# Attention masks and gate on VectorE, a new unit order, and the next layer's modulation moved into the mixed stage

### What is the reference?

```python
shift_l, scale_l, gate_l = split(silu(c) @ ada_w + ada_b, 3)        # per layer, also for c_ctx
h = rms_norm(x, norm_w) * (1 + scale_l) + shift_l
p = split_proj(h @ w_in)                                             # 3104 columns
a = gla_mixer(p)       # two-way gated linear attention in chunks
b = fourier_mix(p)     # 2-D Fourier mixing
c = swa_mixer(p)       # banded attention: 128 positions either way, plus context and a sink
d = na_mixer(p)        # 8 x 16 neighbourhood attention with a bias, plus context
y = concat([a * silu(a_g), b * silu(b_g), c * silu(c_g), d * silu(d_g)]) @ w_out
x = x + gate_l * y
```

### Which lines change?

The masks of d's chunks 2 and 3 go from POOL to DVE, so that POOL has no mask left. The product with the gate goes from POOL to DVE too: the one normalizing product of line 1488 and POOL's product are replaced by four `scalar_tensor_tensor` of 64 columns each, which read PSUM and write `Y`; the semaphore of the POOL product goes, and what waited for it waits for DVE's last product. DVE takes over POOL's waits ahead of an item's first `Y`. In a slot the masks of chunks 0 to 2 come after `value` and `zc` instead of around `value`, `ok` comes before chunk 3, and `fe` after `zc`. The 8 shift and scale blocks of the second layer leave the output projection and follow the 4 gate blocks in the first layer's mixed stage, in slots 23 to 58, one each 5 slots, with the same single load buffer. The output projection uses six PSUM banks instead of five.

```diff
-NMOD = 4
+NMOD = [12, 4]
+MODSTEP = [5, 5]
...
-        t.nrm = ar.ring([128, 4, 64], F32, 2)
...
                     elif p:
-                        it.md = [(1, 0, 512, 0)]
-                        it.mp = [(k, 0, it.w[k], (k - 1) * 512) for k in range(2, len(it.banks))]
+                        it.md = [(k, 0, it.w[k], (k - 1) * 512) for k in range(1, len(it.banks))]
...
+        def mods(t):
+            nonlocal score
+            step, nq = MODSTEP[l], NMOD[l]
+            if t % step == 3 and t // step < nq:
+                put('mod', t // step)
+                score += 1
+            if t % step == 0 and 1 <= t // step <= nq:
+                put('turn', t // step - 1)
+                score += 1
+                if t // step == nq:
+                    put('gate', 0)
...
             chunk(0)
-            phase(('os', 5), ('fs', 5), ('qk', 2))
+            phase(('os', 5))
+            phase(('fs', 5))
+            phase(('qk', 2))
             chunk(1)
-            mask()
-            phase(('at', 4), ('fe', 6))
+            phase(('at', 4))
             if prev:
                 put('value', prev)
             chunk(2)
-            mask()
             if t < n or 0 <= t - 1 < n:
                 put('zc', (at(t), at(t - 1)))
-            phase(('fr', 5), ('q4', 2))
+            phase(('fe', 6))
+            mask()
+            phase(('ok', 4))
+            mask()
+            phase(('fr', 5))
+            phase(('q4', 2))
             chunk(3)
             mask()
-            phase(('ok', 4), ('y', 6))
-            mask()
...
+            phase(('y', 6))
+            mods(t)
...
-    def mod_cols(q):
+    def mod_cols(l, q):
-        return 2048 + q * 256
+        return (l, 2048 + q * 256) if q < 4 else (1, (q - 4) * 256)
...
                 if x >= 5:
-                    e.wait_ge(t.yg.sem, t.yg.at(l, last_of[x - 3] + 1))
+                    e.wait_ge(t.nm.sem, t.nm.at(l, last_of[x - 3] + 1))
...
-                if it.n >= 2:
-                    e.wait_ge(t.yg.sem, t.yg.at(l, it.n - 1))
-                e.tensor_tensor(out=v.nrm[it.n % 2], in0=ov[:, :, 0:64], in1=bc(d[:, 4:8].unsqueeze(2), [128, 4, 64]),
-                                op=ALU.mult).then_inc(t.nm.sem, 1)
+                for h in range(2):
+                    for qi in range(2):
+                        o0, y1 = (h * 2 + qi) * 66, y0 + h * 64
+                        op = e.scalar_tensor_tensor(out=v.Y[it.p % 3][:, qi, y1:y1 + 64], in0=o[:, o0:o0 + 64],
+                                                    scalar=d[:, 4 + h * 2 + qi:5 + h * 2 + qi],
+                                                    in1=v.G[pslot(it.p)][:, qi, y1:y1 + 64], op0=ALU.mult, op1=ALU.mult)
+                op.then_inc(t.nm.sem, 1)
...
+                if l == 0:
+                    e.tensor_tensor(out=self.modT[1][:, 0:16, :], in0=self.modT[1][:, 0:16, :],
+                                    in1=bc(self.abT[1][:, 0:16].unsqueeze(2), [128, 16, 2]),
+                                    op=ALU.add).then_inc(s.m_mod.sem, 1)
+                    self.dve_scale(e, 1, s.m_mod.at(0, 5))
...
-            if not last and n % 4 == 0 and n // 4 < 8:
-                q = n // 4
-                if q >= 2:
-                    e.wait_ge(s.m_mm.sem, s.m_mm.at(0, q - 1))
-                e.dma_start(out=o.mblk[q % 2], in_=self.L[1]['ada_w'][:, q * 256:(q + 1) * 256].rearrange(
-                    "(k p) c -> p k c", p=128)).then_inc(s.ld_m[q % 2].sem, 16)
...
-        banks = (0, 1, 2, 3, 6)
+        banks = (0, 1, 2, 3, 6, 7)
...
-                if not last:
-                    self.pe_outp_mod(e, i)
-        self.stage_end(e)
-
-    def pe_outp_mod(self, e, i):
```

More of the change, by code:

```diff
@@ L934, in attn_items @@
         self.ntypes.append(len({self.na_of[p] for p in qpairs if p}))
-        items, npt, nd, npl = [], 0, 0, 0
+        items, npt, nd = [], 0, 0
         for p in qpairs:
@@ L1131, in mix_moves @@
             moves.append((done[1] + 2, 'mask', 2))
-        for q in range(NMOD):
+        for q in range(NMOD[l]):
             moves.append((slot['mod', q - 1] + 1 if q else -7, 'mod', q))
@@ L1210, in sp_mix @@
                     e.wait_ge(t.qk.sem, t.qk.at(l, mods[x - 1].s + 1))
-                col = self.mod_cols(x)
-                e.dma_start(out=m.blk, in_=self.L[l]['ada_w'][:, col:col + 256].rearrange(
+                lw, col = self.mod_cols(l, x)
+                e.dma_start(out=m.blk, in_=self.L[lw]['ada_w'][:, col:col + 256].rearrange(
                     "(k p) c -> p k c", p=128)).then_inc(s.m_ld.sem, 16)
@@ L1469, in dve_mix @@
                 it = u.x
+                if it.first:
+                    self.pair_ready(e, l, it.p)
+                    k = [x.p for x in self.items[l] if x.first and x.p <= it.p and x.p % 3 == it.p % 3]
+                    if len(k) > 1:
+                        e.wait_ge(t.st[it.p % 3].sem, t.st[it.p % 3].at(l, len(k) - 1))
                 if it.n >= 4:
-                    e.wait_ge(t.yg.sem, t.yg.at(l, it.n - 3))
+                    e.wait_ge(t.nm.sem, t.nm.at(l, it.n - 3))
                 d, o = v.dn[it.n % 4], ps[4]
@@ L1563, in pool_mix @@
         e.tensor_copy(out=a.trib, in_=a.tri).then_inc(g.wx.sem, 1)
-        types = set()
         for u in self.units[l]:
-            if u.what == 'mask':
-                it = u.x
-                ty = self.na_of.get(it.p, 0)
-                for k, c0, c1, m0 in it.mp:
-                    if k != u.k:
-                        continue
-                    if ty not in types:
-                        e.wait_ge(t.mk.sem, t.mk.at(l, 5 + 4 * ty))
-                        types.add(ty)
-                    w = v.PT[(it.pt0 + k) % NPT][:, :, c0:c1]
-                    e.wait_ge(t.ex.sem, t.ex.at(l, it.s0 + k + 1))
-                    e.tensor_tensor(out=w, in0=w, in1=v.NB[ty % 2][:, 2 * it.hg:2 * it.hg + 2, m0:m0 + c1 - c0],
-                                    op=ALU.mult).then_inc(t.mp.sem, 1)
-            elif u.what == 'value':
-                it = u.x
-                if it.first:
-                    self.pair_ready(e, l, it.p)
-                    k = [x.p for x in self.items[l] if x.first and x.p <= it.p and x.p % 3 == it.p % 3]
-                    if len(k) > 1:
-                        e.wait_ge(t.st[it.p % 3].sem, t.st[it.p % 3].at(l, len(k) - 1))
-                y0 = it.hg * 128 + (0 if it.kind == 'c' else 256)
-                e.wait_ge(t.nm.sem, t.nm.at(l, it.n + 1))
-                e.tensor_tensor(out=v.Y[it.p % 3][:, :, y0:y0 + 128].rearrange("p q (h d) -> p h q d", d=64),
-                                in0=v.nrm[it.n % 2].rearrange("p (h q) d -> p h q d", q=2),
-                                in1=v.G[pslot(it.p)][:, :, y0:y0 + 128].rearrange("p q (h d) -> p h q d", d=64),
-                                op=ALU.mult).then_inc(t.yg.sem, 1)
-            elif u.what == 'zc' and u.x[0]:
+            if u.what == 'zc' and u.x[0]:
                 st = u.x[0]
@@ L1912, in act_outp @@
                          func=AF.Copy).then_inc(s.yt.sem, 1)
-            q, r = divmod(n - 3, 4)
-            if not last and r == 0 and 0 <= q < 8:
-                e.wait_ge(s.m_mm.sem, s.m_mm.at(0, q + 1))
-                if q:
-                    e.wait_ge(s.m_tp.sem, s.m_tp.at(0, q))
-                e.activation(out=o.mrow, in_=ps[7][0:2, 0:256], func=AF.Copy).then_inc(s.m_row.sem, 1)
         self.stage_end(e)
@@ L1937, in dve_outp @@
                 e.wait_ge(s.mm.sem, s.mm.at(l, b + 1))
[L1938 removed]
+                e.tensor_tensor(out=o.xo[n % 3][:, h * 512:(h + 1) * 512], in0=ps[banks[b % 6]],
                                 in1=o.xt[n % 3][:, h * 512:(h + 1) * 512], op=ALU.add).then_inc(s.add.sem, 1)
[L1940 to L1948 removed]
         self.stage_end(e)
```

70 lines of the change are left out of this document (12 added, 58 removed).

### What did one profiled run look like?

The page is one execution under the profiler, slowest core; times in us unless marked ns, Lnnn a source line. Parts: engine busy times, 40 slices in busy tenths (PEclk is TensorE's granted clock), DMA queues, the critical chain, the costliest instruction groups (busy, mean ns, idle before and its releaser), DMA issues.

```text
span 2410.1 us, 44673 instructions; the slowest of 8 cores (2383.8 to 2410.1 us)
## 1 busy us (share of the span) xinstructions
PE 1622.1 (67%) x12084; PEld 914.2 (38%) x12244; DVE 1215.0 (50%) x3168; ACT 1246.2 (52%) x2617; POOL 890.1 (37%) x1144
## 2 busy tenths in 40 slices
PE   5399999990566666562838783499977266663647
PEld 1154445540334444341623331255545133332523
DVE  0156667763355557775832221267775134564732
ACT  1476677752565666663701112577756355663511
POOL 0124444455244447775040001134452334465101
PEclk8699999995676666665669897699988577776569
DMA  8424443316432223315047767433333722213267
GB/s 279 138 79 101 115 118 98 99 62 193 128 109 65 70 69 83 83 52 163 12 164 238 254 221 267 140 93 102 103 107 121 217 66 81 76 46 80 80 195 241
DMA packets 200324, 301.64 MB, mean 125 GB/s; under 512 B 46530, under 2 KB 152516, under 8 KB 194644
## 3 DMA queue, kind: packets, MB, share of 16 engines
q1 hardware_dynamic: 179524, 225.99, 31.9%
q0 software_dynamic: 20560, 72.79, 9.2%
HBM read 209.54 MB, written 85.89 MB: 123 GB/s over the span
## 4 chain that ended last, share of the span: by engine, by line
PE 42%; DMA 16%; issue 11%; ACT 10%; DVE 9%; POOL 7%; SPq 4%; DVEq 1%; POOLq 1%; ACTq 0%; another core or an unknown queue 0%
PE psb L616 17%; PE psb L1871 6%; ACT work L1383 4%; DMA work<-Ymix 4%; DMA work<-wp 4%; POOL work L1577 4%; DMA work<-xin 3%; PE psb L1275 3%; PE psb L598 2%; PE psb L1255 1%; PE psb L1695 1%; ACT work L671 1%; PE psb L1346 1%; PE psb L1679 1%; PE psb L1854 1%
## 5 line engine op out<-in xcount | busy, mean ns | idle before, releaser
L616 PE MATMUL psb<-work 128*128 128x512 bf16 (+2 forms) x2698 | 587.5, 377 | 16.3 <-ACT work L681 13.0
L616 PEld LDWEIGHTS psb<-work 128*128 128x128 bf16 x2752 | 272.1, 99 | 317.5 <-issue 29.7
L1383 ACT ACTIVATE work<-psb 128x1024 bf16<-128x1024 f32 (+2 forms) x334 | 293.0, 898 | 92.5 <-PE psb L1255 91.4
L1275 PE MATMUL psb<-work 128*128 128x65 bf16 x2300 | 128.3, 230 | 129.3 <-POOL work L1577 113.4
L1255 PE MATMUL psb<-work 64*128 64x256 bf16 (+1 forms) x1324 | 141.0, 317 | 105.5 <-DMA work<-Gs 70.7
L1871 PE MATMUL psb<-work 128*128 128x512 bf16 x775 | 192.4, 404 | 1.7 <-issue 0.4
L1467 DVE TENSOR_TENSOR work<-work 128x512 bf16<-128x512 bf16 x144 | 92.3, 642 | 191.2 <-ACT work L1383 191.0
L1938 DVE TENSOR_TENSOR work<-psb,work 128x512 f32<-128x512 f32 x100 | 69.2, 692 | 227.1 <-PE psb L1871 227.1
L1911 ACT ACTIVATE work<-psb 128x1024 bf16<-128x1024 bf16 x50 | 51.2, 1024 | 251.6 <-PE psb L1854 251.6
L671 ACT ACTIVATE work<-psb,keep 128x128 bf16<-128x128 f32 x488 | 174.7, 444 | 2.0 <-PE psb L598 2.0
L887 POOL TENSOR_TENSOR work<-work 128x384 f32<-128x384 f32 x54 | 59.5, 1102 | 311.7 <-DVE work L810 311.6
(11 more groups left out here) (176 smaller groups left out, 3406.2 us busy)
## 6 DMA issues: line engine op xcount, KB each, us to landing
work<-xin SPq DMA_DIRECT2D x68, 512.0 KB, 5.4
work<-X SPq DMA_DIRECT2D x50, 512.0 KB, 4.5
work<-wp SPq DMA_DIRECT2D x16, 1552.0 KB, 8.8
work<-ada_w SPq DMA_DIRECT2D x24, 1024.0 KB, 8.1
X<-work POOLq DMA_DIRECT2D x34, 512.0 KB, 7.0
work<-Aqkv SPq DMA_DIRECT2D x53, 256.0 KB, 3.4
work<-Ymix SPq DMA_DIRECT2D x50, 256.0 KB, 5.0
Gs<-work POOLq DMA_DIRECT2D x12, 1024.0 KB, 5.6
```

What stands on the lines that cost most here:

```text
L616: mm = e.matmul(ps[2 + m % 4][:, 0:hi - lo], lhsT=p.hT[i % 3][:, q, :], rhs=p.W[:, q, lo:hi], start=(q == 0), stop=(q == 7))
L1275: mm = e.matmul(ps[4][:, o0:o0 + 65], lhsT=v.PT[(it.pt0 + k) % NPT][:, h, c0:c0 + 128], rhs=V[pslot(kt // 2)][:, kt % 2, hv * 66:hv * 66 + ...
L1383: e.activation(out=v.PT[b % NPT][:, :, 0:w], in_=self.ps4[:, i:i + 2, 0:w], func=AF.Exp).then_inc(t.ex.sem, 1)
```

### How fast was the old version?

| | us |
|---|---|
| three timed runs, median (lowest to highest) | 2476.37 (2407.48 to 2483.59) |
| the profiled execution, its own time | 2411.63 |
| its span on the slowest core (core 0) | 2410.1 |
| all cores' spans | 2383.8 to 2410.1 |
| mixed stage, first layer, on core 0 (from 598 to 1109) | 511 |
| output projection, first layer (from 1258 to 1474) | 216 |
| mixed stage, second layer (from 1918 to 2206) | 288 |
| output projection, second layer (from 2319 to 2404) | 85 |

### What was predicted before the run?

The first layer's mixed stage was taken as bound by waits, paced by POOL's masks. From 2411.6 us, -58 (masks and order), -12 (second layer), -35 (output projection) and +32 (modulation blocks) gave 2339 us, 3.0% less; range 2275 to 2405.

### What happened to the run time?

| | before | after |
|---|---|---|
| four timed runs, median (lowest to highest), us | 2449.02 (2407.48 to 2483.59) | 2274.2 (2261.77 to 2279.87) |
| the profiled execution, us | 2411.63 | 2272.28 |
| span of its slowest core, us | 2410.1 (core 0) | 2270.7 (core 3) |

A forecast was written before the change was run, and what follows sets the result against it.

The forecast's parts named there:

- the first rival: Whole kernel: all PE waits for masks end (-101 - 12), output projection gains 46, blocks cost 20: 2273 us; chance 0.10.
- What bounds it: First layer's mixed stage: no engine is full; the 32 masked neighbourhood items pace it, PE waiting 101.1 us for POOL's mask.
- Masks and order of units: First layer's mixed stage: 2.2 us gained for each of 14 pairs, 1.5 for each of 18, 58 us in all.
- The failed step in it: Mixed stage, DVE: mask of chunk 3 waits behind `ok` and `fr`; 2.3 us replace POOL's 4.0 in the first stretch, 3.5 in the second.
- its slower rival: Whole kernel: DVE's idle time stays because its waits are dependencies, and added work stands on top: 2466 us; chance 0.07.
- Line 1520 beside POOL: Mixed stage, DVE: the line takes 0.42 us alone, 1.85 inside POOL's mask; about 1.3 us a pair comes back.
- The rival in which DVE's masks hold POOL up: DVE's 32 masks of 0.7 us delay POOL's remaining operations, line 1596 among them: 22 us more, 2361 us; chance 0.07.
- DVE as the fullest engine: First layer's mixed stage, second stretch: DVE busy for 10.7 of a pair of 12.7 us, 84%; first stretch 9.5 of 12.1.
- The gate product: Per item on DVE: four operations take 0.8 us instead of one of 0.42, +0.4, showing only through DVE's load.
- Second layer: Second layer's mixed stage: PE's wait of 12.3 us for POOL's mask is gained, between 0 and 30.
- The modulation: Output projection -35 us without 8 blocks; first layer's mixed stage +32, at 4.0 us for each block.
- The sixth bank: Output projection: the sixth PSUM bank gains nothing, since loads are what is waited for.

### Why was the prediction right in direction and short in size?

- **The time.** The median of 2274 us lies 1 us under the stated range (2275 to 2405), and on the number of the first rival (2273). That rival's terms don't match as well as its sum: it had -81 for the first mixed stage, -12 for the second and -46 for the output projection, where -67, -29 and -41 were found, so the agreement of the sum is luck.
- **What bounds it.** Right that the first mixed stage was bound by waits and that POOL's masks were the largest of them. Taken as the whole pace of the stage it was wrong: order and masks each take 40 to 45 us off the stage when the other is in place.
- **Masks and order of units** (58 us forecast). With the modulation set aside (the run that has it back), this stage went from 510 to 427 us: 83. By the starts of the value products of d items, the first 14 pairs took 213 us before and take 164, 3.5 us less for each where 2.2 was forecast; the 17 after them took 250 and take 219, 1.8 less where 1.5 was forecast. So the miss lies mostly in the first stretch.
- **The failed step in it** is the sentence "The order puts the mask of chunk 3 behind DVE's `ok` and `fr`": the order was priced only as a delay for one mask. What it takes away was not priced: before, the mask of chunk 1 stood ahead of `at` on DVE's queue and waited for the exponential, and with it waited `at`'s product and, a slot later, `qk` behind it, for both of which PE waits. The runs priced it: 68 us for the order alone on the kernel before, 64 us when only the place of this mask is undone. The 191 us of DVE's idle time stood in the earlier trace rows, and I read only the mean durations beside it; where the prediction speaks of that idle time, in its slower rival, it puts it down to PE, while the rows name the exponential. PE's waits showed a part: its wait of 25.6 us for `at`'s product was the second largest of the stage, ahead of the 18.7 that the prediction takes as the next to matter, and stands among the rows left out of the earlier trace rows. The Trainium skill (TensorE: Matmul & The Clock Gate, section "Architectural detail: the array is 16× 32×32, not 1× 128×128") says that the queues of ScalarE and VectorE are strictly first in, first out. The trace agrees: with the mask ahead of `at` DVE is idle for 178 us ahead of masks (78.5 + 99.9), with the mask behind it for 29.
- **Line 1520 beside POOL.** Right: 0.754 us on average before, 0.474 after. The run with the masks on POOL again showed that the order alone moves that operation out of POOL's way; the run with the unused POOL operation, that POOL's work then slows masks as well. The rival in which DVE's masks hold POOL up had no effect that shows: POOL's operations got no longer (line 1596 averaged 0.499 us, its successor 0.451).
- **DVE as the fullest engine.** With the modulation back the median pair without a block takes 10.4 us in the first 14 and 12.9 after them, where 12.1 and 12.7 were forecast: short in the first half, right in the second, where DVE is the fullest engine as forecast (155 of 192 us, 81%, against 84%). In the first half ACT is fuller (153 of 191 us against DVE's 144). DVE's load of 9.5 us a pair there was not worked out in full (7.9 + 1.4 + 0.8 make 10.1, so 0.6 would have to come back); the change has 143 us over 16 pairs, 8.9, as masks cost 0.70 and 0.45 us and not 0.79 and 0.59.
- **The gate product.** Right: 0.86 us for the four, 0.8 forecast, and no effect by its place beyond the intervals.
- **Second layer** (12 us). Short, 29, and the term counted one wait, not the one that the order takes away. With the order alone the stage gains 28 us although PE still waits 12.7 us for POOL's mask; what shrinks is the wait for line 1596, which the prediction let stand because the step keeps its place: 39.6 us over the stage before, 21.1 with the order alone, 14.2 after the change (where the wait for `qk` grows from 23.9 to 36.9). Undoing the order costs 19 us, undoing the masks 4.
- **The modulation.** Both terms had the right sign. The output projection gained 41 (35 forecast). A block cost 2.0 to 2.4 us and not 4.0, although it still stands for 3.56 us in the chain shown: the part that the other engines make up for was taken too small. The sum of the two is about 22 us by the stages and 18 by the ratios, where 3 was forecast. The sixth bank wasn't tried by itself.
- **Shown but unsettled.** Parts undone one at a time (37, 0, 59 and 18 us) make 114 of 142 us. The rest is within the intervals, or belongs to pairs of parts; no run tells which. Nor does one tell how much of the first half's gain comes by way of the clock, which rose there from 0.71 to 0.87.

### What carries over to other kernels?

On an engine that works strictly in order, look for the instruction that waits longest and ask what stands ready behind it: moving a waiting mask behind ready work gave at least as much here as giving the slow masks to a faster engine. The idle time before a group counts as much as its duration, even where the engine is far from full. Here work on GpSimd was not free for VectorE even where nobody waited for it.

### What did the runs show of the hardware that was not expected?

The 90 unused GpSimd products of 1024 or 512 columns cost 2% of the kernel by what they do to VectorE: an operation with two inputs from SBUF took 2.12 us instead of 0.446, while those that read PSUM beside it took 0.27 to 0.67 us as always. The Trainium skill (SBUF — State Buffer, section "SBUF: two separate sides") names just this pair, a VectorE operation with two SBUF inputs against a GpSimd operation that reads SBUF; the trace agrees. Unused matmuls that raised the granted TensorE clock from 0.65 to 0.71 up to 0.86 in the first mixed stage took 15 us off that stage and changed the kernel's time by 0.4%, not clearly more than nothing.
